# Router and one-hot products on column strips, cache pages in one transfer on two queues, and no zero writes in a two-layer transformer kernel

**Profiler page.** The page is one execution under the profiler, slowest core; times in us unless marked ns, Lnnn a source line. Parts: engine busy times, 40 slices in busy tenths (PEclk is TensorE's granted clock), DMA queues, the critical chain, the costliest instruction groups (busy, mean ns, idle before and its releaser), DMA issues. The chain is left out here.

```text
span 5338.8 us, 47576 instructions
## 1 busy us (share of the span) xinstructions
PE 3763.1 (70%) x15057; PEld 2281.0 (43%) x15058; DVE 1782.4 (33%) x3980; ACT 894.4 (17%) x1631; POOL 514.0 (10%) x668
## 2 busy tenths in 40 slices
PE   5699353563187699949979999144778446879994
PEld 1344232341045344424438888143566333544442
DVE  1200577662513111140016665414544211321113
ACT  0100222220001000020013332012444200100001
POOL 0000321210000000010011111002211000000001
PEclk8899566675576799969979988565788656879997
DMA  9421210002013796231220000131000112185563
GB/s 337 157 76 58 75 34 20 20 14 61 24 38 110 270 320 227 100 119 63 77 73 28 29 29 1 39 87 40 16 17 2 52 48 70 45 319 188 189 217 134
DMA packets 280313, 510.39 MB, mean 96 GB/s; under 512 B 40933, under 2 KB 134461, under 8 KB 279368
## 3 DMA queue, kind: packets, MB, share of 16 engines
q1 hardware_dynamic: 253372, 432.66, 23.7%
q0 software_dynamic: 11648, 42.08, 2.2%
q10 hardware_dynamic: 15100, 33.22, 1.6%
HBM read 431.26 MB, written 80.87 MB: 96 GB/s over the span
## 5 line engine op out<-in xcount | busy, mean ns | idle before, releaser
L740 PE MATMUL z_ps<-w_cols,featT 128*128 128x438 f32 (+1 forms) x1664 | 626.4, 536 | 3.5 <-PEq L113 3.5
L740 PEld LDWEIGHTS z_ps<-w_cols,featT 128*128 128x128 f32 x1664 | 315.1, 191 | 314.1 <-issue 314.1
L2235 PE MATMUL g_ps<-wg,xT 128*128 x736 | 327.0, 598 | 1.7 <-issue 0.9
L2252 PE MATMUL y_ps<-wd,hT 128*128 x736 | 326.8, 597 | 1.3
L2235 PE MATMUL u_ps<-wu,xT 128*128 x736 | 323.4, 592 | 0.0
L2292 DVE TENSOR_TENSOR hid<-sg,u_ps 128x512 f32<-128x512 f32 x46 | 31.6, 687 | 607.6 <-PE u_ps L2235 607.6
L765 DVE COPY z_cols<-z_ps 128x438 f32<-128x438 f32 (+1 forms) x52 | 32.1, 617 | 600.5 <-PE z_ps L740 501.4
L975 ACT ACTIVATE prob<-lg,nmax 128x128 f32<-128x128 f32 (+7 forms) x192 | 143.7, 748 | 478.8 <-DVE nmax L958 473.4
L824 PE MATMUL mix_ps<-w_out_cols,featT 128*128 128x512 f32 x512 | 222.2, 594 | 0.0
L2235 PEld LDWEIGHTS g_ps<-wg,xT 128*128 128x128 f32 x736 | 141.2, 192 | 179.4 <-issue 179.4
L2235 PEld LDWEIGHTS u_ps<-wu,xT 128*128 128x128 f32 x736 | 140.0, 190 | 175.9 <-issue 175.9
(11 more groups left out here) (731 smaller groups left out, 5825.6 us busy)
## 6 DMA issues: line engine op xcount, KB each, us to landing
wg<-in_w_expert_gate SPq DMA_DIRECT2D x32, 2048.0 KB
wu<-in_w_expert_up SPq DMA_DIRECT2D x32, 2048.0 KB, 9.7
wd<-in_w_expert_down SPq DMA_DIRECT2D x32, 2048.0 KB, 9.8
w_ada<-in_w_ada SPq DMA_DIRECT2D x24, 2048.0 KB, 17.7
y_slots<-y_rows ACTq DMA_DIRECT2D x46, 512.0 KB, 8.0
cx<-z_even SPq DMA_DIRECT2D x24, 512.0 KB, 4.7
w_cols<-in_o_w_in SPq DMA_DIRECT2D x12, 886.0 KB, 6.8
z_odd<-z_cols SPq DMA_DIRECT2D x48, 221.5 KB
```

Of the source, the lines that this page charges most:

```text
L740: last = pe.matmul(acc[q % 4][:, 0:n], featT[:, k, m * P:(m + 1) * P], w[i % 2][:, k, 0:n], start=(k == 0), stop=(k == KC - 1))
L2235: last = pe.matmul(ps[:, :], xT[:, j, :], wt[:, ring, j, :].rearrange("p one f -> p (one f)"), start=(j == 0), stop=(j == KC - 1))
L2252: last = pe.matmul(y_ps[:, cols], hT[:, f, :], X.down[:, ring, f, cols] .rearrange("p one f -> p (one f)"), start=(f == 0), stop=(f == FC ...
```

**Timings so far.**

- median of 3 runs: 5355.51 us (5351.43 to 5359.94)
- the profiled execution's own time: 5340.56 us
- its span: 5338.8 us
- granted TensorE clock, mean: 0.796
- busy TensorE: 3763.1 us (70%)
- busy TensorE weight load (overlaps): 2281.0 us (43%)
- busy VectorE: 1782.4 us (33%)
- busy ScalarE: 894.4 us (17%)
- busy GpSimd: 514.0 us (10%)

**Computes.**

```python
def gather_pages(pool, page_table):
    g = pool[page_table]
    return g.reshape(g.shape[0], -1, *g.shape[3:])
...
def even_mixer_sample(h, kv_pool, kidx_pool, conv_buf, page_table, w_in, w_out, q_norm, k_norm,
                      conv_w, conv_b, rel_bias):
...
    kidx_all = jnp.concatenate([gather_pages(kidx_pool, page_table), ki], axis=1)
...
        sel_past = kv_pool[page_table[bi, pidx // PAGE_SIZE], pidx % PAGE_SIZE]
...
    o_a = dsa_core(q, qi, wi, past + jnp.arange(t), kidx_all, gather_kv, rel_bias, n_keep)
...
def route(x, w_router, b_router):
    n = x.shape[0]
    s = jax.nn.sigmoid(x.astype(jnp.float32) @ w_router.astype(jnp.float32))
    sel = (s + b_router.astype(jnp.float32)).reshape(n, N_GROUPS, EXPERTS_PER_GROUP)
...
    _, i2 = lax.top_k(within, TOP_K)
```

**Change tried.** A router tile goes through four strips of 32 columns of the array: the weights are padded to 32 columns and become the stationary side, four chunks of the inner dimension are summed in four strips, ScalarE copies the four partial sums, and one product with stacked identities adds them. The one-hot products of routing go the same way. In the sample stages the keys and values of a page come in one transfer into one tile that holds all sequences, so SyncE no longer waits for buffers; the index keys (layer 0) and every second page (layer 1's selected and compressed caches) are issued by GpSimd; the window comes in one transfer a sequence. The loops over sequences are unrolled. The zero writes are gone, and finite values (rows of `x_prompt`) are copied into those blocks at the start of the first projection.

```diff
 class Router:
-        self.w = tile_of(nc, c, "w_router_sb", [P, KC, NEXP])
+        self.w = tile_of(nc, c, "w_router_sb", [P, KC, 32])
...
-            last = pe.matmul(self.l_ps[0:rows, t, :], featT[:, k, t * P:t * P + rows], self.w[:, k, :],
-                             start=(k == 0), stop=(k == KC - 1))
-        last.then_inc(self.summed, 1)
+            last = pe.matmul(self.part_ps[k % 4 * 32:(k % 4 + 1) * 32, 0:rows], self.w[:, k, :],
+                             featT[:, k, t * P:t * P + rows], start=(k < 4), stop=(k >= 4))
+        last.then_inc(self.parts_summed, 1)
+
+    def copy_parts(self, act, t, rows):
+        act.wait_ge(self.parts_summed, t + 1)
+        if t:
+            act.wait_ge(self.summed, t)
+        act.copy(self.part[:, 0:rows], self.part_ps[:, 0:rows]).then_inc(self.part_copied, 1)
+
+    def fold_parts(self, pe, t, rows):
...
+        pe.wait_ge(self.part_copied, t + 1)
+        pe.matmul(self.l_ps[0:rows, t, :], self.part[:, 0:rows], self.fold[:, :], start=True, stop=True)\
+          .then_inc(self.summed, 1)
 stage_modulate, scalar:
                 for t in range(1, NM):
                     copy_tile(t)
+                    if router is not None and t >= 2:
+                        router.copy_parts(act, t - 2, P)
 stage_modulate, tensor:
                     if router is not None and t:
                         pe.wait_ge(copied, t)
-                        router.logits(pe, featT, t - 1, P)
+                        if t >= 2:
+                            router.fold_parts(pe, t - 2, P)
+                        router.sum_parts(pe, featT, t - 1, P)
 stage_route:
-                if fill:
-                    act.wait_ge(filled, 6)
-                    rest = G["y_slots"].rearrange("(k p) (n w) -> p k n w", p=P, w=256)[:, ALWAYS:BLOCKS, :, :]
-                    for k in range(BLOCKS - ALWAYS):
-                        act.dma_start(rest[:, k, :, :], zero_rows[:, :].unsqueeze(1).broadcast_to([P, D // 256, 256]))\
-                           .then_inc(outputs_filled, 16)
-                    act.wait_ge(outputs_filled, 16 * (BLOCKS - ALWAYS))
...
-                    last = pe.matmul(slot_ps[:, :], part_hit[q // GROUP % 2][:, q % GROUP, :], row_hit[:, q, :],
-                                     start=(q == 0), stop=(q == PAIRS - 1))
+                    last = pe.matmul(strip_ps[q % 4 * 32:(q % 4 + 1) * 32, :], row_hit[:, q, :],
+                                     part_hit[q // GROUP % 2][:, q % GROUP, :], start=(q < 4), stop=(q >= PAIRS - 4))
 stage_project:
+def finite_slots(sp, G, sem):
+    at, end, n = ALWAYS * P, BLOCKS * P, 0
+    while at < end:
+        rows = min(SEQ, end - at)
+        sp.dma_start(G["y_slots"][at:at + rows, :], G["x_prompt"][0, 0:rows, :]).then_inc(sem, 16)
+        at, n = at + rows, n + 16
+    return n
 sample_logits:
-                turns(sp, NB, TURN, one)
+                for b in range(NB):
+                    load_keys(sp, b, KV, keys_loaded[b])
                 sp.wait_ge(l_stored, stores * NB)
+
+            @block.gpsimd
+            def _(pool):
+                for b in range(NB):
+                    if more and b >= TURN:
+                        pool.wait_ge(ki_transposed if kidx else k_transposed, b - 1)
+                    load_more(pool, b, KV, Ki[b % TURN] if kidx else None, more_loaded[b % TURN])
 page_loads:
-        for dst, cache_view, sem in sources:
-            sp.dma_start(dst(j), cache_view(page)).then_inc(sem, 16)
+def page_loads(eng, G, b, pages, cache, dst, sem):
+    for j in pages:
+        at = b * PAGES + j
+        page = eng.value_load(G["pages"][0:1, at:at + 1], min_val=0, max_val=cache.shape[0] - 1)
+        eng.dma_start(dst(j), cache[page]).then_inc(sem, 16)
 stage_compress:
+        def load_pages(eng, first):
+            for s in range(1, CSEQ):
+                if s >= CROWS:
+                    for i in range(4):
+                        eng.wait_ge(bank_T[i], s - CROWS + 1)
+                for j in range(first, PAGES, 2):
+                    at = (s - 1) * PAGES + j
+                    page = eng.value_load(G["pages"][0:1, at:at + 1], min_val=0, max_val=cache.shape[0] - 1)
+                    eng.dma_start(rows[s % CROWS][:, j, :], cache[page]).then_inc((rows_loaded, more_loaded)[first][s % CROWS], 16)
...
+                load_pages(sp, 0)
...
+                load_pages(pool, 1)
```

More of the change, by code:

```diff
@@ L507, in _ @@
                 if router is not None:
-                    router.gpsimd(pool)
+                    router.gpsimd(pool, G)
             @block.scalar
@@ L539, in _ @@
                     copy_tile(t)
+                    if router is not None and t >= 2:
+                        router.copy_parts(act, t - 2, P)
                 if router is not None:
+                    router.copy_parts(act, TILES - 1, P)
+                    router.copy_parts(act, TILES, NB)
                     router.scores(act)
@@ L601, in _ @@
                         pe.wait_ge(copied, t)
-                        router.logits(pe, featT, t - 1, P)
+                        if t >= 2:
+                            router.fold_parts(pe, t - 2, P)
+                        router.sum_parts(pe, featT, t - 1, P)
                 if router is not None:
+                    router.fold_parts(pe, TILES - 1, P)
                     pe.wait_ge(copied, NM)
-                    router.logits(pe, featT, TILES, NB)
+                    router.sum_parts(pe, featT, TILES, NB)
+                    router.fold_parts(pe, TILES, NB)
         clear_signals(nc, sems + (router.sems if router is not None else []))
@@ L684, in load, with stage_project @@
             sp.dma_start(self.w[i % 2][:, ks, 0:n], self.view[:, ks, c0:c0 + n]).then_inc(self.loaded[i % 2], 16)
-def stage_project(nc, G, W, prompt_rows, sample_rows):
+def finite_slots(sp, G, sem):
[5 more added lines that the diff above has]
+    return n
+def stage_project(nc, G, W, prompt_rows, sample_rows, fill=False):
     featT = G["featT"]
@@ L707, in _ @@
             def _(sp):
+                filling = finite_slots(sp, G, slots_filled) if fill else 0
                 for i, (c0, n) in enumerate(chunks):
@@ L725, in _ @@
                     sp.wait_ge(z_stored[b], 16 * (TILES + 1) * len(chunks[b::2]))
+                if fill:
+                    sp.wait_ge(slots_filled, filling)
             @block.gpsimd
@@ L1394, in __init__, with sample_logits @@
         self.cat = tile_of(nc, c, "s_cat", [NB, D])
-def sample_logits(nc, G, st, name, load_keys, n_tiles, branch, V, kidx=None):
+def sample_logits(nc, G, st, load_keys, keys, load_more, more, n_tiles, branch, KV, kidx=None):
     ident = G["ident"]
@@ L1409, in sample_logits @@
     with ExitStack() as c:
-        K = [tile_of(nc, c, f"s_K{i}", [P, n_tiles, P]) for i in range(TURN)]
-        Ki = [tile_of(nc, c, f"s_Ki{i}", [P, n_tiles, HD]) for i in range(TURN)]
+        Ki = [tile_of(nc, c, f"s_Ki{i}", [P, n_tiles, HD]) for i in range(TURN if kidx else 0)]
         KT = tile_of(nc, c, "s_KT", [P, past + 1])
@@ L1421, in sample_logits @@
         new_ps = bank_of(nc, c, "s_new_ps", [NH, 2])
-        sems = signals(nc, c, "keys_loaded0 keys_loaded1 kidx_loaded0 kidx_loaded1 staged k_transposed kT_copied "
-                              "ki_transposed kiT_copied l_summed l_copied r_summed r_copied l_stored sp_passed pe_passed")
-        keys_loaded, kidx_loaded = sems[0:2], sems[2:4]
+        sems = signals(nc, c, "more_loaded0 more_loaded1 staged k_transposed kT_copied "
+                              "ki_transposed kiT_copied l_summed l_copied r_summed r_copied l_stored")
+        keys_loaded = signals(nc, c, " ".join(f"keys_loaded{b}" for b in range(NB)))
+        more_loaded = sems[0:2]
         (staged, k_transposed, kT_copied, ki_transposed, kiT_copied, l_summed, l_copied, r_summed, r_copied,
-         l_stored, sp_passed, pe_passed) = sems[4:]
+         l_stored) = sems[2:]
         spans = [(a, min(a + 512, past)) for a in range(0, past, 512)]
@@ L1450, in one @@
                     b = i * TURN + s
-                    if kidx and has(i, s, TURN, 1):
+                    if kidx and b:
                         dve.wait_ge(r_summed, b)
@@ L1464, in one @@
                            .then_inc(kiT_copied, 1)
-                    if has(i, s, TURN, TURN):
+                    if b >= TURN:
                         dve.wait_ge(l_stored, (b - 1) * stores)
@@ L1469, in one @@
                     dve.tensor_copy(L[s][:, past:past + 1], new_ps[:, 0:1]).then_inc(l_copied, 1)
-                turns(dve, NB, TURN, one)
+                for b in range(NB):
+                    one(b // TURN, b % TURN)
             @block.scalar
@@ L1482, in one @@
                         act.activation(R[s][:, past:past + 1], new_ps[0:IDXH, 1:2], ACT.Relu).then_inc(r_copied, 1)
-                    if has(i, s, TURN, 1):
+                    if b:
                         act.wait_ge(l_stored, b * stores)
@@ L1491, in one @@
```

(97 more changed lines are left out.)

73 lines of the change are left out of this document (34 added, 39 removed).

**Forecast.** TensorE's idle waits for transfers and a stage's end, not its multiplying, were taken as the bound. Gains 130 + 30 + 34 + 9 = 203, less some 8, took 5355.5 to about 5160 us; 8 times in 10 between 5115 and 5215.

**Effect.**

| | before | after |
|---|---|---|
| median | 5353.47 us (4 runs, 5338.26 to 5359.94) | 5136.62 us (4 runs, 5131.41 to 5143.34) |
| span of the profiled execution | 5338.8 us | 5133.8 us |
| granted TensorE clock, mean | 0.796 | 0.814 |

The ratio is 0.96, 95% interval 0.9576 to 0.9623: 216.9 us off the median, where 195 were forecast.

What follows compares the result with a forecast made beforehand.

Steps and rivals of the forecast that it cites:

- Pages in the sample stages: TensorE's idle time before the transposes of cached keys: 130 of 166.7 us come back; each stage's first page is still awaited.
- 10.4 us a sequence in layer 0: Layer 0's sample stage: TensorE's own chain, transposes to last product, sets the pace, or GpSimd's issuing; SyncE needs about 9.
- The compress stage: Layer 1's compressed cache: from 8 to 4 pages a queue, period from 8.8 us to about 5.5, worth 30 us.
- The zero writes: Before layer 0's experts: TensorE's 46.3 us wait for the stage's end falls to layer 1's 12.3, so 34 us off.
- the wait at the end of layer 1's routing: Layer 1's 12.3 us wait, without zero writes, taken as what would be left of layer 0's 46.3.
- Their replacement cost nothing: First projection: the fill replacing the zero writes runs under it, bound by its products, and should cost nothing.
- The router: Router tiles: strips cut the products' 3.43 us, but ScalarE's two copies join the chain; only some 5 us in two layers.
- the 5 and 4.7 of the forecast: Router tile: 5 us before; about 4.7 after, as transposes, two copies, fold and strips in a chain.
- The one-hot products: Routing's one-hot products: 4 us off, besides the router's 5.
- The 8 us set aside: Whole kernel: some 8 us lost to resets and more instructions, taken from the summed gain of 203.
- The forecast's case for a slower kernel: Sample stages: GpSimd needs 3 us or more per direct transfer, giving about 5395 us; slower had chance 0.03.

**Why the prediction was right, and where it was off.**

**What the gain was.** The change took 217 us off (5353.5 to 5136.6), and 173 of the 205 us between the two traces come from the stages that read cache pages. There the time for a sequence was the time that one queue needed to issue its pages, not bandwidth and not TensorE. With everything else of the change kept and all pages on SyncE's queue, the kernel took 5216.5 us, 80 more; with everything kept and keys and values in two transfers, 5186.3, 50 more. Each puts SyncE back to two transfers a page in layer 0, and each made a sequence there 13.3 to 13.5 us long instead of 9.55; with three transfers, in the kernel before, it was 18.5. SyncE did not wait for buffers there even in the kernel before (192 transfers, never more than 2.04 us from one to the next), so the gain does not come from the wait that the new tile removed. The share of the transfer engines in use went from 0.26 to 0.57 on the selected pages, so they had room.

The Trainium skill, DMA: Bandwidth & Descriptors, section "Issuing engines are not separate DMA queues", says that issuing from several engines saves only the sequencer's time, "which is usually small relative to the DMA itself". The first half agrees with the 80 us, which are issue time; the second does not hold here, with 1.1 us to read a page's number and issue it and a median of 1.8 us to landing for the 64 KB transfers of before.

**Pages in the sample stages (forecast 130 us, measured 149.8).** The mechanism was right, the size too small. By stage, layer 0 gave 70.9, the selected pages 69.1, the window 9.8 (6.4 to 9.8 by the trace that is taken). The idle time before the transposes of cached keys fell by 132.9 us (166.7 to 33.8), as forecast. What the forecast left out is that TensorE's own work gets shorter too: it priced that work (10.4 us a sequence in layer 0) by the trace of before, at the clock that TensorE had between its waits. Without them the clock of the selected pages' logits rose from 0.58 to 0.84, as the windows of before and after show:

```profile
4251.70:4357.00 105.30, 44.20 (x112) 17.81 (x112) 9.87 (x28) 8.10 (x8) 0.00 (x0) 0.58 0.26 72
```

```profile
4120.30:4164.00 43.70, 29.38 (x112) 12.41 (x112) 9.86 (x28) 8.10 (x8) 14.07 (x27) 0.84 0.57 170
```

The same 112 products were busy 44.20 us and then 29.38, so 14.8 of the 69.1 us come with the clock. In layer 0's logits it went from 0.66 to 0.81 and the busy time from 64.93 to 58.37, another 6.6. These 21.4 us are about the 19.8 that the forecast lacked. In four kernels the clock rose in the order in which the waits shrank: in layer 0 it was 0.66 at 18.5 us a sequence (before), 0.73 at 13.5 (all pages on SyncE), 0.75 at 13.3 (two transfers) and 0.81 at 9.55; on the selected pages 0.58 at 14.0, 0.60 at 9.0, 0.69 at 7.1 and 0.84 at 5.5.

**The compress stage (forecast 30 us, measured 23.2).** The new period was right: 5.56 us, (3441.02 - 3402.09) / 7, against 5.5 forecast and 9.0 before; but the forecast gives no working for 5.5, so this may be luck. The step that failed is the count: 30 us is the forecast's 3.3 us (8.8 less 5.5) nine times over, and only the seven periods between the eight sequences shrank, 7 x 3.4 = 24 us. The wait before the first sequence did not: it was 16.05 us and 15.10 before. Its pages on SyncE's queue still stand behind four weight transfers, whose issue took 10.17 us, as the timeline of after shows; GpSimd's half was issued long before.

```profile
3381.59 10.17 SPq L3338 DMA_DIRECT2D cmp_w_sb<-in_d_cmp_w  x4
3393.04 45.05 SPq L3322 DMA_DIRECT2D cmp_rows<-in_cache_d_cmp  x32
```

With all pages on SyncE the stage took 84.1 us, as before (85.0). In the three other traces with two queues, none of which changed this stage, it took 56.2 to 58.4 us instead of 61.8, and the first wait 13.1 to 14.8, so the gain is 23 to 29 us by the trace that is taken.

**The zero writes (forecast 34 us, measured 33.4).** With them put back the kernel took 5170.0 us, and the stage 34.2 us longer. The forecast took the wait at the end of layer 1's routing, where they never were, for what would be left in layer 0, and that was the right yardstick. Their replacement cost nothing, as forecast: the first projection's products took 299.5 us in the kernel before and 299.4 with the copy beside them.

**The router (forecast 5 us in two layers, measured 9.5 by the traces).** The order of the chain was read rightly: the two copies of ScalarE stand between one tile's transposes and the next. A tile of the new router at the lower clock, from the kernel with the zero writes back, shows it:

```profile
1603.63 1.97 PE L601 MATMUL hT_ps<-ident,h_tile 128*128 128x128 f32 x8
1605.63 1.01 ACT L529 COPY featT_ffn<-hT_ps 128x1024 f32<-128x1024 f32 x1 [3.67 <-PE hT_ps L601]
1606.54 0.27 ACT L1926 COPY r_part_sum<-r_part_ps 128x128 f32<-128x128 f32 x1
1606.96 0.58 PE L1932 MATMUL r_l_ps<-r_fold,r_part_sum 128*128 128x16 f32 x2 [1.36 <-ACT r_part_sum L1926]
1607.47 1.08 PE L1918 MATMUL r_part_ps<-featT_ffn,w_router_sb 128*32 128x128 f32 x16
1608.48 1.97 PE L601 MATMUL hT_ps<-ident,h_tile 128*128 128x128 f32 x8
```

The same in the changed kernel, once its clock had risen to 1.00:

```profile
1620.31 1.09 PE L601 MATMUL hT_ps<-ident,h_tile 128*128 128x128 f32 x8
1623.06 0.65 PE L1918 MATMUL r_part_ps<-featT_ffn,w_router_sb 128*32 128x128 f32 x16
1623.64 1.09 PE L601 MATMUL hT_ps<-ident,h_tile 128*128 128x128 f32 x8
```

At the lower clock the products fell from 3.43 us to 1.08, but the tile only from 5.01 to 4.85, near the 5 and 4.7 of the forecast; at the higher clock they are 0.65 and 3.33, and no trace shows the old products at that clock. In the kernel with the zero writes back, where the clock hardly rose, the stage gained 1.7 us, near the forecast's 2.5 a layer. The step that was mis-sized is the tile at the higher clock: the forecast had no case in which it rises. The Trainium skill, TensorEngine Tiling (Array Packing), section "PSUM Bottleneck", says that after tiling the copy out of PSUM may be what bounds; the trace agrees, with 1.36 us of waiting for the copies in each tile at either clock.

**The one-hot products (forecast 4 us, measured none).** The slot list was ready 2.8 us earlier (31.1 to 28.3 us after the scores in layer 0, 31.0 to 28.1 in layer 1). But the routing stage ends when SyncE has issued the third expert's last weights, 39.6 us after the first, and that does not depend on the slot list. TensorE's wait at the barrier in layer 1 grew from 12.3 to 15.7 us, and the time from the scores to the last expert's input stayed at 588.2 and 588.7. The step that failed was to add this term without asking what ends the stage. No run has these products alone as before.

**The 8 us set aside** for resets and longer code are not seen in any stage. The sum came out 22 us short: by 19.8 us for the pages and 4.5 for the router, both priced at the lower clock, and by these 8; against that stand 6.8 us too many for the compress stage, 4 for the one-hot products and 0.6 for the zero writes. So the total is closer than some of its terms.

**What to carry to other kernels.**

Where a stage waits for many small transfers, count the issues on each queue before the bytes: one transfer a page fewer on the queue, by either part of the change alone and with the rest of it in place, took the period of a sequence from 18.5 us to 13.4, and both together to 9.55. Price what remains after a wait is gone also at the higher clock, for the wait may be what holds the clock down. And before a shorter chain is added to a sum, look for what else the stage's last barrier waits for.

**What was not expected of the hardware.**

GpSimd issued a page in 1.14 us with the read of its number, SyncE in 1.12. The forecast's case for a slower kernel rested on 3 us or more for GpSimd.

The old router's stage kept TensorE's clock at 0.50, 1.2 GHz, while its records show it busy without a gap (10.00 of 10 us in this window of the changed kernel with the old products):

```profile
1629.00:1639.00 10.00, 10.00 (x50) 10.00 (x49) 4.99 (x4) 2.02 (x2) 0.00 (x0) 0.50 0.19 70
```

With the new products it was busy for 21.50 of 37.10 us and reached 0.78 in one trace, and 0.54 over the stage in another (26.41 of 41.50 us). The Trainium skill, TensorE: Matmul & The Clock Gate, section "What's actually happening", says that the clock is set by how busy the engine has been; by the busy share of the records the traces show no such order here: the stretch without a gap had the lowest clock. Why is open.

The same prompt code took 678.2 to 701.3 us in six traces. Of the 13.9 us between before and after, 11.2 lie in one stretch, in which the clock differed; first in the trace of before and then after:

```profile
1060.00:1070.00 10.00, 9.16 (x53) 6.26 (x52) 4.53 (x8) 3.99 (x6) 3.98 (x5) 1.00 0.00 1
1070.00:1080.00 10.00, 8.45 (x34) 4.21 (x34) 2.83 (x5) 4.57 (x10) 3.13 (x3) 1.00 0.00 1
```

```profile
1060.00:1070.00 10.00, 9.31 (x30) 5.24 (x29) 2.38 (x3) 3.12 (x5) 3.22 (x3) 0.67 0.01 2
1070.00:1080.00 10.00, 9.31 (x31) 5.25 (x29) 2.83 (x5) 3.12 (x5) 1.96 (x2) 0.67 0.00 0
```

In six traces this stretch came out in two lengths 11.2 us apart, three times each (125.8 or 137.0 us from the last index features to the last selection), whatever had been changed elsewhere. A difference of 10 us between two single traces of this kernel says little until the stages that were left alone have been compared.
